# A two-layer decoder trunk on one core: a moved fetch, a moved pair of low parts and moved score blocks around the token-major projections

**Trace summary.** The page is one execution under the profiler, slowest core; times in us unless marked ns, Lnnn a source line. Parts: engine busy times, 40 slices in busy tenths (PEclk is TensorE's granted clock), DMA queues, the critical chain, the costliest instruction groups (busy, mean ns, idle before and its releaser), DMA issues.

```text
span 1374.2 us, 24096 instructions
## 1 busy us (share of the span) xinstructions
PE 1327.7 (97%) x9602; PEld 1067.5 (78%) x9602; DVE 777.4 (57%) x1057; ACT 584.1 (43%) x920; POOL 380.8 (28%) x354
## 2 busy tenths in 40 slices
PE   6999999999999999999999998998999999999999
PEld 5877777777657888888888887776778888888887
DVE  3774556555446766426665447555577663366642
ACT  5564435534234444214444445455554441244421
POOL 3458567657442111001110135532021110011100
PEclk9999999999999999999999999999999999999999
DMA  7100111011312333322233232212023332232331
GB/s 310 47 33 18 52 37 49 21 45 41 140 55 70 95 104 115 100 74 94 92 106 106 80 103 77 77 47 92 2 92 93 105 121 94 76 92 93 125 112 38
DMA packets 29605, 114.10 MB, mean 83 GB/s; under 512 B 3280, under 2 KB 5072, under 8 KB 28624
## 3 DMA queue, kind: packets, MB, share of 16 engines
q1 hardware_dynamic: 29520, 112.89, 24.8%
HBM read 110.78 MB, written 2.10 MB: 82 GB/s over the span
## 4 chain that ended last, share of the span: by engine, by line
PE 86%; DVE 4%; ACT 3%; issue 2%; POOL 1%; DVEq 0%; ACTq 0%; POOLq 0%
PE bank L525 83%; PE bank L814 1%; PE bank L1153 1%; ACT arena L1230 0%; ACT L1227 0%; ACT L1420 0%; DVE in_lo L1812 0%; DVE cos_part L2172 0%; PE bank L1042 0%; DVE sin_part L2145 0%; DVE b_lo L1812 0%; ACT w_hi L1230 0%; DVE sm_second L2225 0%; PE bank L1065 0%; DVE arena L1801 0%
## 5 line engine op out<-in xcount | busy, mean ns | idle before, releaser
L525 PE MATMUL bank<-in_hi,w_hi 128*128 128x512 f32 x704 | 274.9, 390 | 0.9 <-DVE in_lo L1812 0.9
L1230 ACT ACTIVATE w_hi<-ring 128x1024 fp32r<-128x1024 f32 (+1 forms) x144 | 162.3, 1127 | 264.5 <-PE bank L525 264.3
L525 PE MATMUL bank<-in_hi,w_lo 128*128 128x512 f32 x704 | 273.9, 389 | 0.0
L525 PE MATMUL bank<-in_lo,w_hi 128*128 128x512 f32 x704 | 273.9, 389 | 0.0
L1787 DVE TENSOR_TENSOR w_lo<-ring,w_hi 128x1024 fp32r<-128x1024 f32 (+1 forms) x124 | 165.2, 1332 | 64.6 <-ACT w_hi L1230 64.2
L2490 POOL TENSOR_TENSOR z_raw<-silu,conv 128x512 f32<-128x512 f32 x40 | 51.5, 1288 | 537.8 <-DVE conv L2096 503.4
L525 PE MATMUL bank<-arena 64*64 64x64 f32 (+4 forms) x4220 | 175.6, 237 | 15.0 <-ACT arena L1230 4.2
L525 PEld LDWEIGHTS bank<-arena 64*64 64x64 f32 (+2 forms) x4220 | 149.3, 136 | 50.6 <-issue 40.6
L525 PEld LDWEIGHTS bank<-in_hi,w_hi 128*128 128x128 f32 x704 | 132.2, 188 | 29.6 <-DVE in_lo L1812 1.3
L525 PEld LDWEIGHTS bank<-in_lo,w_hi 128*128 128x128 f32 x704 | 132.2, 188 | 27.7 <-issue 0.5
L525 PEld LDWEIGHTS bank<-in_hi,w_lo 128*128 128x128 f32 x704 | 132.2, 188 | 27.5
(11 more groups left out here) (246 smaller groups left out, 2109.9 us busy)
## 6 DMA issues: line engine op xcount, KB each, us to landing
ring<-w_ring SPq DMA_DIRECT2D x120, 512.0 KB, 3.5
ring<-w_ring SPq DMA_DIRECT2D x32, 704.0 KB, 4.1
ring<-w_pairs SPq DMA_DIRECT2D x18, 512.0 KB, 3.7
arena<-w_mem SPq DMA_DIRECT2D x2, 2048.0 KB, 20.5
y<-xT SPq DMA_DIRECT2D x2, 1024.0 KB, 8.1
arena<-w_ring SPq DMA_DIRECT2D x4, 512.0 KB, 4.1
x<-xT SPq DMA_DIRECT2D x1, 2048.0 KB, 7.7
outT<-x SPq DMA_DIRECT2D x8, 256.0 KB, 2.0
```

The costliest lines, as they stand in the source:

```text
L525: return nc.tensor.matmul(out, lhsT, rhs, start=first, stop=last, skip_group_check=True)
L1230: return nc.scalar.activation(out, in_, ACT.Copy)
```

**Old kernel.**

| what | value |
| --- | --- |
| time, median of 3 runs (lowest, highest) | 1376.47 us (1375.98, 1377.83) |
| the profiled execution: its time, its span | 1376.04 us, 1374.2 us |
| TensorE matmul busy | 1327.7 us (97%) |
| TensorE weight load busy | 1067.5 us (78%) |
| VectorE, ScalarE, GpSimd busy | 777.4, 584.1, 380.8 us |
| mean DMA rate | 83 GB/s |
| chain that ended last | PE 86%, DVE 4%, ACT 3%, issue 2% |

**Computes.**

```python
# layer 0: rwkv7_time_mix, six pairs of heads, then out projection and conv_ffn
kvp = f32(rmsnorm(x, kv_norm) @ kv_w)                  # shared keys and values
k_sh = apply_rope(rmsnorm(heads(kvp[..., :768]), kv_k_norm), cos, sin)
v_sh = heads(kvp[..., 768:])
p = f32(rmsnorm(x, attn_norm[1]) @ b_w_in[0])          # queries: 12 dilated heads, 4 memory heads
q = apply_rope(rmsnorm(heads(p[..., :768]), b_q_norm[0]), cos, sin)
# three groups of four heads: windows 128, 512, 2048 with dilation 1, 4, 16
s = einsum(q, k) / 8 ; s = where(valid, s, -1e30)
o = softmax-weighted values, mixed over the groups by their denominators
x = x + concat([o, memory_attention(...)]) @ b_w_out[0]
x = x + conv_ffn(x, ...)
```

**Patch.**

- The low and high parts of the key and value stream for row slices 4 and 5 are made in turn 8 in place of turn 7, and for slices 6 and 7 in turn 9 in place of turn 8; ScalarE's wait names the same tile as before for each pair.
- The DMA of the masks is issued after the ninth projection tile in place of after the last output-projection tile.
- The scores of dilated step 1 are computed in slot 6 of the last projection tile, into banks 4 to 7, in place of behind the tile in banks 0 to 3. The waits for the last values move to step 2. Mask, bound and exponentials of step 1 move ahead accordingly; the exponentials of step 0 stand after the first of three value copies, and VectorE's copy of the last values stands behind the normalisation of step 0.
- In the tail, the outputs of step 5 stand ahead of the wait for the last masked scores in place of two pieces later.
- In the RWKV turn, ScalarE's two copies of the second inverse level stand ahead of its copy of the new pair's key part.

```diff
 GROUPS, PARTS, TURNS = 5, 4, 16
+KV_AT = 5, 6, 8, 9
 OWN_AT = (13, 0), (13, 1), (14, 0), (14, 1), (15, 0), (15, 1), (17, 0), (17, 1)
...
                 one(n, n)
-            sp.dma_start(mask[:, :, :], masks.rearrange("p (r t) -> p r t", t=6 * P)).then_inc(sem("tables_in"), 16)
+                if n == N_PROJ + 2 * SLOTS:
+                    sp.dma_start(mask[:, :, :], masks.rearrange("p (r t) -> p r t", t=6 * P)).then_inc(sem("tables_in"), 16)
             for half in range(2):
...
                     pe.wait_ge(sem("da_sm"), 2 * n)
+                    if n == 2:
+                        pe.wait_ge(sem("p_v"), 3)
+                        pe.wait_ge(sem("p_v_last"), 1)
                 elif n:
-                    pe.wait_ge(sem("p_v"), 3)
-                    pe.wait_ge(sem("p_v_last"), 1)
+                    pe.wait_ge(sem("da_sm"), 2)
                 else:
...
                     pe.wait_ge(sem("ma_y"), 3 * RES)
-                first = 0 if n else 4
+                first = 0 if n >= 2 else 4
                 for q in range(3):
...
                         own_outputs(n)
-                if (s, slot) == (19, 1):
-                    scores(0)
+                if s == 19 and slot in (1, 6):
+                    scores(slot // 6)
...
                 q.then_inc(used, 1)
-            scores(1)
...
                 outputs(n - 1)
+            outputs(last - 2)
             pe.wait_ge(sem("da_sm"), 2 * 2 * RES)
...
             weights(last - 1)
-            outputs(last - 2)
             out_b_memory(1)
...
                     root(ysd, ysd, HD, lnx_eps).then_inc(sem("y_sd"), 1)
+                if back:
+                    inverse_y(j, 1)
                 if front:
...
                         mem_exps(0, 3)
-                if back:
-                    inverse_y(j, 1)
                 if front:
...
                     root(tok_rstd, bank[7][:, 0:8], D, rms_eps).then_inc(sem("x_sd"), 1)
-                if 5 <= s <= 8:
-                    act.wait_ge(used, N_PROJ + s)
-                    for k in range(2 * s - 10, 2 * s - 8):
+                if s in KV_AT:
+                    k0 = 2 * KV_AT.index(s)
+                    act.wait_ge(used, N_PROJ + 5 + k0 // 2)
+                    for k in range(k0, k0 + 2):
                         gained_high(G_KV, k)
...
                         values_out(g, r).then_inc(sem("p_v"), 1)
-                    exps(0)
+                        if r == 0:
+                            exps(0)
+            exps(1)
             for k in range(2, 4):
...
             for n in range(2 * RES):
-                if n + 1 < 2 * RES:
+                if 0 < n < 2 * RES - 1:
                     exps(n + 1)
...
                 dve.wait_ge(sem(f"da_sc{b}"), n + 1)
-                first = 2 * b if n else 4 + 2 * b
+                first = 2 * b if n >= 2 else 4 + 2 * b
                 V.tensor_tensor_reduce(sm[n % 3][:, b, :], psum[:, first:first + 2, :].rearrange("p b t -> p (b t)")[:, 0:6 * P],
...
                         rope_sum(g - 1, r)
-                if 5 <= s <= 8:
-                    for k in range(2 * s - 10, 2 * s - 8):
+                if s in KV_AT:
+                    k0 = 2 * KV_AT.index(s)
+                    for k in range(k0, k0 + 2):
                         gained_low(G_KV, k, 3 * KD + 1)
...
                     softmax_bound(0)
+            for b in range(2):
+                masked(1, b)
+            softmax_bound(1)
+            normalised(0)
             dve.wait_ge(used, N_PROJ + GROUPS * PARTS)
...
                 .then_inc(sem("p_v_last"), 1)
-            normalised(0)
-            for b in range(2):
-                masked(1, b)
-            softmax_bound(1)
             for n in range(2 * RES):
...
                     normalised(n)
```

**Effect.** Run time stayed within half a per cent, down by 0.45%.

The changed kernel takes 1369.68 us (median of five runs, 1368.41 to 1371.08) against 1375.98 us for the kernel before (five runs, 1374.53 to 1377.83): 6.3 us less, ratio 0.9955, 95% interval 0.994 to 0.9969. Forecast were 1367.5 us and 9 us.

The account below looks back on a forecast made before the run. TensorE was taken to bound the kernel wherever the change acts. Gains of 5.1 (projections), 1.1 (first dilated steps), 1.5 (tail) and 1.4 us (RWKV) summed to 9 us, giving 1367.5 us, between 1363.5 and 1371.5 us.

Parts of the forecast that it names:

- The wait in the projections: Projections, third token block of group 2: 4.0 us wait and 1.6 us of slow matmuls go; about 5 us gained.
- The 0.5 us charged for low parts that come late: Projections: moved low parts, needed by tiles 10 and 11, end only just before; 0.5 us taken off the gain.
- The RWKV copy: RWKV turns: half of ScalarE's 0.57 us key copy leaves TensorE's way, 0.28 us in five turns, 1.4 us gained.
- The first dilated steps: Dilated attention: step 1's scores inside the last tile save 1.1 us of the 4.0 us waits on masked scores.
- The tail: Tail: outputs of step 5 fill the last of the waits on masked scores, 1.5 us gained.
- The strongest way to end slower: Projections: masks hold weight tiles in the same queue for longer than 9 us; then about 1379 us; chance of slower 0.04.

**Why the prediction was right, and where it was not.**

The main cause of the gain is one move on VectorE and ScalarE: in the projections, the low and high parts of four slices of the key and value stream now stand behind the rotation of the query group in place of ahead of it. Done alone in the kernel before, this takes 6.0 us off the median (1370.3 against 1376.27 us) and 5.4 us off its own stage, and TensorE's 4.0 us wait for the rotated block is gone. ScalarE's reordered copy in the RWKV turns, done alone, takes 2.2 us off; the whole change takes off only 6.3 us, and by the traces the first dilated steps lose 2.2 us again. The time forecast was 1367.5 us in a range of 1363.5 to 1371.5 us, and the measured 1369.68 us lies in it. Part of that is luck: of the four terms of the sum only the largest came out in mechanism and size; the RWKV term was forecast too small, the tail's too large and that of the first dilated steps with the wrong sign, and the errors partly cancel.

- The wait in the projections (forecast 4.0 us of wait and 1.6 us of slow matmuls, less 0.5 us): right, 5.4 us by the trace. Behind the wait the kernel before had matmuls 0.42 to 0.43 us apart, and the granted clock was 0.54 from 849 to 852 us, close to the lower of TensorE's two levels (1.2 GHz of 2.4), after TensorE had stood idle for 4.0 us; without the wait it stays at 1.00. The Trainium skill, "TensorE: Matmul & The Clock Gate", under "Wait — 56ns, not 53.3ns?", gives 426.7 ns from start to start for 512 columns on the slow clock; the traces agree for the slow level, and show some 0.229 us per matmul on the fast one where that section has 0.2157 us; for this kernel the measured figure counts. The 0.5 us charged for low parts that come late was not needed: no wait for them shows. Part of the gain was ScalarE's, which the forecast left out: with only VectorE's low parts moved, the stage gained 4.2 us and the time fell by 3.6 us, since ScalarE's high parts still delayed the square for which VectorE waits before it rotates, and TensorE then waited 1.3 us for GpSimd's rotated heads.

- The RWKV copy (forecast: half of 0.57 us, in five turns, 1.4 us): the mechanism was right, the term too small. The whole 0.57 us leaves the chain, in four turns; the stage shrank by 2.4 us, and with this move alone the kernel took 1374.09 us, 2.2 us less than before. The copy put ahead, for which the forecast feared a wait for matmuls, started at once, right behind the square root.

- The first dilated steps (forecast: 1.1 us won by computing the scores of step 1 inside the last tile): this step failed, and with the wrong sign. The stretch from the 19th tile to the transposes of step 5 is 2.2 us longer than before. With the scores put back behind the tile, and all else as in the changed kernel, the way from the first projection to the output projection is 2.3 us shorter by the traces and the median is 1368.96 us; a kernel that keeps the moved scores and differs from that one besides only in the tail, run side by side with it, took 1370.89 us. The forecast said that the normalisation of step 0 still stands ahead of TensorE's next work, but not that it now waits, in VectorE's order, behind the mask of step 1, and so for scores that TensorE reaches only late in the last tile: VectorE idles 2.97 us there. With the normalisation put ahead of that mask the first transposes came 1.1 us earlier; the time, 1368.73 us, can't be told from the whole change. The exponentials of step 1, ready early, gain nothing, because step 1's normalisation stands behind the mask of step 2. The Trainium skill, "Perfetto Trace Analysis", under "Tensor Engine Instruction (MATMUL, LD_WEIGHTS)", calls VectorE, ScalarE and GpSimd strict FIFO; these traces agree: of VectorE's idle 2.97 us here the last 1.0 us, and of an idle 3.47 us in the tail the last 1.5 us, pass while the exponentials that the next normalisation needs are done (at 935.4 and 974.57 us), and it still stands behind the awaited instruction. The larger part of the loss in this profile, 1.6 us, is TensorE's clock, which is lower behind the waits of these steps; what makes it fall here stays open. The masks' earlier DMA bought next to nothing: with only the low and high parts moved, and the masks late, the way from the projections to the output takes 192.6 us, and with early masks and the new tail besides, but the scores in their old place, 192.3 us.

- The tail (forecast: 1.5 us, as the outputs of step 5 fill the last wait for masked scores): failed in size, and its reading of the trace before was wrong. TensorE's three waits for masked scores, 4.0 us in all, were 0.24, 2.67 and 1.08 us long, and the one in the tail is the last of them, so 1.5 us could not come out of it. The stretch became 0.2 us shorter; with the outputs put back in their old place it was only 0.16 us longer. The moved outputs wait 0.62 us themselves, until ScalarE has copied the outputs before them out of the same bank, and TensorE's last transposes wait 0.28 us for a normalisation that VectorE reaches only after copying the transposes before them. The wait of 2.67 us, at the scores of step 3, stays in every kernel profiled.

- The strongest way to end slower, masks that hold up the weight tiles, did not come: the masks' DMA landed in 6.9 us, and TensorE shows no wait for the projections' weights behind it.

By stage, the profiled execution of the changed kernel against that of the kernel before: 0.8 us of late start, -2.4 us in the RWKV turns, 0.1 us up to the projections, -5.4 us there, +2.2 us in the first dilated steps and -0.2 us in the tail give -4.9 us, the difference of the two spans (1374.2 and 1369.3 us). The medians differ by 6.3 us; the profiled execution of the changed kernel is the longest of its five.

**What to carry to other kernels.**

When TensorE waits for an engine, read what stands ahead of the awaited instruction in that engine's queue: moving work that is needed later behind it gave 5.4 us, while giving TensorE other work in the meantime gave 0.2 us or cost time wherever the awaited instruction itself came no earlier. When a producer is moved up, move its consumers' place in the in-order queue as well, or an early result waits behind a late one; here that brought the next transposes 1.1 us earlier, though the time didn't confirm a gain. Before counting on a wait to be filled, read how long that one wait is. A wait of TensorE may cost more than its length, since matmuls behind it can run at the lower clock; count them in the trace.

**What the runs showed of the hardware.**

TensorE's clock was lowered from 952 to 956 us (granted 0.57, 0.50 and 0.65) in the profiles of all three kernels that have the moved scores, the changed one, the one with the outputs in the old place and the one with the normalisation ahead, and it was 1.00 there in the profiles of the kernel before and of the four kernels without the moved scores. No single wait ahead of the fall was longer than 2.7 us: in the changed kernel 1.80, 0.21, 1.75 and 2.66 us came before it, where the kernel with the scores put back has 0.94, 0.24, 1.85 and 2.67 us and keeps the full clock. What in this small difference decides it stays open; turning VectorE's order, which shortened two of these waits and lengthened one (0.76, 1.29, 0.68 and 2.67 us), did not bring the clock back. The price varies: the matmuls in the lowered stretch took 1.6 us more than at full clock in the changed kernel and in the one with the normalisation ahead, and 2.9 us more in the one with the outputs in the old place. So it does behind the wait of 4.0 us in the projections: in the kernel before, the first matmuls still start 0.23 us apart, and the starts 0.42 to 0.43 us apart run from 848.57 to 851.56 us, 3.0 us; in the kernel that has only the RWKV order changed they run from 844.73 to 848.99 us, 4.3 us, and the first matmul behind the wait is slow already.
